# A softmax-branch unit moved between the last new values and the last outputs, and the mixed values taken in three pieces

## The chip, the cores and the metric

The kernel runs on all 8 cores of one Trainium2 chip. The cores form two dies, 0 to 3 and 4 to 7. Every core computes the whole layer for its own 64 of the 512 output tokens; no core waits for another. The metric is the device time in microseconds (us) of the slowest core.

## The reference

One layer of a hybrid decoder, cut to what matters here (B is 1, 528 tokens with 16 meta tokens ahead, width 1024):

```python
h = rmsnorm(h_res, norm1_g)
proj = h @ w_in                      # queries, keys, values of both branches, gates
y_a = fox_attention(fq, fk, fv, log_f) @ w_branch_a      # softmax branch, 8 heads of 64
o_b = gated_delta_rule(gq, gk, gv, beta, g)              # recurrent branch, 8 heads of 128
o_b = rmsnorm(o_b, gdn_norm_g) * silu(gz)
y_b = o_b @ w_branch_b
mixed = gates[0] * y_a + gates[1] * y_b
h_res = h_res + mixed @ w_out
h = rmsnorm(h_res, norm2_g)
up = causal_dwconv(h @ w_up, ffn_conv_w)                 # 1024 -> 2 x 2816
out = h_res + (silu(u_gate) * u_val) @ w_down            # 2816 -> 1024
```

All is float32. The delta rule is a scan over chunks of tokens, and its state passes from chunk to chunk.

## The kernel before

The activations lie with channels on the partitions and tokens along the row. From the end of the window stage on, each core carries only its 66 own tokens (64 and 2 for the convolution). Weights come as units of 128 x 1024 values (512 KB), in the order in which they are used, on one queue that SyncE (SP) fills: `ring` has 6 places, and the buffers of finished stages (`score_mem`, `key_mem`, `m_mem`, `v_mem`, `merge_mem`, three `late` buffers) serve as further places (LOADS, L237 to L248). SP issues the loads in one fixed order and waits ahead of each until its place is free; the waits for the three `late` buffers are written out at L617 to L626 (old keys read, last new values computed, both raw outputs taken by ScalarE).

The program of each engine is a fixed list, and engines are tied by semaphores. Stages around the change, on TensorE:

- The scan (L1026 to L1098). CHAINS has 12 entries, 6 chunks by 2 halves of 4 heads. For each entry TensorE forms the old values under the keys (`seen_by_keys`, L1042), turns the next keys and values (L1031), computes the growth of the state (`growth`, L1071) or, for the last chunk, `outputs` (L1083, L1084), and `new_values` (L1058) into bank 6 or 7. ScalarE copies the new values to `u_new` (L1492), and growth or outputs of that entry wait for the copy. In the loop, entry n's new values come after entry n-1's growth or outputs. So at the end TensorE runs outputs(10), new_values(11), outputs(11), with nothing between the last two.
- The post stage, first part (L1110 to L1129): the softmax branch `y_a` in 4 units "a", each 2 blocks of 4 tiles by `post_block` (L1101), into banks 4 and 5. Between them stand the sums of the normalisation of `o_b`: before unit 1, the squares' sums (L1116, 8 products, waiting for `o_sq`); before unit 3, the spread of the roots over the partitions (L1122), which waits for ScalarE's root (L1502) and VectorE's reciprocal and two products (L1988, L1993).
- Second part (L1132 to L1134): `y_b` in 8 units "b" of 8 tiles into banks 2 and 3. VectorE waits for unit 3, then for unit 7 (L2009), multiplies 4 blocks by the gate (L2010) and adds the other branch (L2013); this gives `mixed` in two halves.
- Third part (L1135 to L1138): TensorE waits for both halves of `mixed` (L1135), then runs 8 units "out" (`mixed @ w_out`) into banks 0 and 1.
- The MLP (L1186): 44 units "up" (L1163) and 22 "down" (L1176) in 11 groups, the units "down" following three groups behind; VectorE convolves each group (L2041, L2044, L2046).

A tile of 128 columns is either multiplied whole or as two column tiles of 64 (`tiles_of_block`, L55); a float32 product shows as two MATMUL records, each with its LDWEIGHTS. An "a" unit has 32 records, a "b" or "out" unit 26.

Of the kernel before, what the change touches and what calls it, by code (L numbers as in the profile page):

```python
# [17 lines left out]
ALU = mybir.AluOpType  # L18
# [11 lines left out]
KD = D // P  # L30
EPS = 1e-6
FOX_HEADS, FOX_DIM = 8, 64
FOX_BLOCKS = FOX_HEADS * FOX_DIM // P
HEADS, DH = 8, 128
HH = HEADS // 2
# [11 lines left out]
BANK_BLOCKS = 4  # L47
# [70 lines left out]
LAST_UP = [MLP.index(("up", (g + 1) * GROUP_UNITS - 1)) for g in range(GROUPS)]  # L118
POST = ([("a", n) for n in range(A_UNITS)] + [("b", j) for j in range(KD)] + [("out", j) for j in range(KD)] + MLP)
HALO = 4  # L120
RING = 6
# [152 lines left out]
def build_trunk(nc, x_t, w_small, w_units, params, consts, selects, mask, tri, tri_solved, out_t):  # L274
    ctx = ExitStack()
    with ctx:
# [436 lines left out]
        def _(pe):  # L713
# [361 lines left out]
            def outputs(n):  # L1075
# [9 lines left out]
                mm.then_inc(sem("o_done"), 1)  # L1085

            for which in range(2):
                turn_block(0, which)
            for n in range(len(CHAINS) + 1):
                if n < len(CHAINS) and CHAINS[n][0]:  # L1090
                    seen_by_keys(n)
                if n + 1 < len(CHAINS):
                    for which in range(2):
                        turn_block(n + 1, which)
                if n:
                    (growth if CHAINS[n - 1][0] < NT - 1 else outputs)(n - 1)
                if n < len(CHAINS):
                    new_values(n)  # L1098


            def post_block(unit, bank, j, x, tiles=KD, at=0):  # L1101

                for k in range(tiles):
                    for cols in COLUMN_TILES if tiles < KD else tiles_of_block(j, k):
                        mm = nc.tensor.matmul(ps[cols, bank, j * OWN:(j + 1) * OWN], unit_tile(unit, at + k)[:, cols],  # L1105
                                              x[:, k * OWN:(k + 1) * OWN], start=(k == 0), stop=(k == tiles - 1))
                return mm


            pe.wait_ge(sem("vk_taken"), 2 * len(CHAINS))  # L1110
            for n in range(A_UNITS):
                if n == 1:

# [4 lines left out]
                if n == 3:  # L1118

                    for half in range(2):  # L1120
                        pe.wait_ge(sem("o_normed"), 4 + half)
                        nc.tensor.matmul(own_pair(0)[:, half, :], ones[0:OWN, :], own_halves(own_root)[0:OWN, half, :],  # L1122
                                         start=True, stop=True).then_inc(sem("o_sum"), 1)
                wait_loaded(pe, ("a", n))
                for side in range(2):
                    j = 2 * n + side
                    mm = post_block(("a", n), 4 + j // BANK_BLOCKS, j % BANK_BLOCKS, fox_o_flat, FOX_BLOCKS,
                                    side * FOX_BLOCKS)
                mm.then_inc(UNIT_USED, 1)  # L1129
            pe.wait_ge(sem("pads"), 2)  # L1130
            pe.wait_ge(sem("ob"), 2)
            for j in range(KD):  # L1132
                wait_loaded(pe, ("b", j))
                post_block(("b", j), 2 + j // BANK_BLOCKS, j % BANK_BLOCKS, ob_flat).then_inc(UNIT_USED, 1)  # L1134
            pe.wait_ge(sem("mixed"), 2)  # L1135
            for j in range(KD):
# [387 lines left out]
        def _(dve):  # L1524
# [481 lines left out]
            dve.wait_ge(sem("gated"), 1)  # L2006
            for half in range(2):
                blocks = slice(half * HH, (half + 1) * HH)
                dve.wait_ge(UNIT_USED, USED_NO[("b", (half + 1) * HH - 1)])  # L2009
                nc.vector.tensor_tensor(flat(gate[1][:, blocks, :]), flat(gate[1][:, blocks, :]),  # L2010
                                        ps[:, 2 + half, 0:HH * OWN], ALU.mult).then_inc(sem("gated"), 1)
                dve.wait_ge(sem("gated"), half + 2)
                nc.vector.tensor_tensor(mixed[:, blocks, :], gate[0][:, blocks, :], gate[1][:, blocks, :], ALU.add  # L2013
                                        ).then_inc(sem("mixed"), 1)
# [185 lines left out]
```

## Time and profile before

| | |
|---|---|
| median of 3 runs | 435.88 us |
| lowest, highest | 432.89, 436.61 us |
| the profiled execution's own time | 434.55 us |
| its span on the slowest core (core 6) | 432.7 us |
| spans of the 8 cores | 426.5 to 432.7 us |
| mean granted TensorE clock of the 8 cores | 0.972 to 0.989 |
| busy share, core 6 | TensorE 94%, weight load 87%, VectorE 60%, ScalarE 32%, GpSimd 34% |
| weights read | 79.8 MB on SP's queue |

The profiled execution's own time is 1.85 us longer than the span of its slowest core. A granted clock of 1.00 is TensorE's upper level of 2.4 GHz, 0.50 is the lower, 1.2 GHz. In the trace "PE" is a matrix product, "PEld" its weight load; the number in brackets at the end of a row is the idle time before it, and what ended it.

### The profile page before, as it was taken

To read this page: it belongs to the slowest core of one execution; us is meant where nothing else is said; L and a number is where in the kernel's file an instruction comes from. 1 tells how busy PE (TensorE), PEld (TensorE's weight loads), DVE (VectorE), ACT (ScalarE), POOL (GpSimd) and SP (SyncE) were. 2 spreads that over 40 slices of the span, in tenths; PEclk is the share of its full clock that TensorE was granted. 3 is DMA by queue.
4 is the path that set the end of the run, shared out by engine and by line. 5 is a ranking of instruction groups with operands and counts; after the bars stand their busy time and mean duration, and the time that the engine had idled before them with its cause. 6 is when DMAs were issued, how large, how long until landed. Compare 5 with 4: busy or idle time off the path is not lost.

```text
span 432.7 us, 12862 instructions; the slowest of 8 cores (426.5 to 432.7 us)
## 1 busy us (share of the span) xinstructions
PE 407.9 (94%) x5646; PEld 374.9 (87%) x5646; DVE 261.4 (60%) x489; ACT 138.4 (32%) x247; POOL 148.2 (34%) x219
## 2 busy tenths in 40 slices
PE   4899989899989899999999999999999999999996
PEld 3699979889989799999999778899989899877772
DVE  6897789848563837374676987699812114424422
ACT  4757432554244241142431478411120010000000
POOL 5373333223218999898982900000000000000000
PEclk9999998999999999999999999999969999999998
DMA  8961263515362516545254820799199999999800
GB/s 223 318 234 50 88 255 96 198 53 197 79 214 69 197 48 232 161 147 196 102 202 166 220 59 3 260 320 318 47 364 328 334 332 325 321 334 342 281 3 26
DMA packets 32517, 83.75 MB, mean 194 GB/s; under 512 B 12445, under 2 KB 12445, under 8 KB 32461
## 3 DMA queue, kind: packets, MB, share of 16 engines
q1 hardware_dynamic: 25952, 79.83, 54.9%
q10 hardware_dynamic: 5965, 1.23, 1.6%
q0 software_dynamic: 544, 1.87, 1.5%
q8 instruction: 45, 0.74, 0.7%
q14 instruction: 11, 0.09, 0.1%
HBM read 81.56 MB, written 1.36 MB: 192 GB/s over the span
## 4 chain that ended last, share of the span: by engine, by line
PE 70%; DVE 16%; ACT 4%; issue 4%; POOL 2%; DMA 2%; ACTq 0%; SPq 0%; DVEq 0%; POOLq 0%
PE ps L719 19%; PE ps L1163 13%; PE ps L1105 7%; PE ps L798 6%; PE ps L1176 5%; DVE conv_out L1691 3%; PE ps L1031 2%; PE ps L1058 2%; PE ps L1071 2%; PE ps L1042 2%; PE ps L881 2%; DMA x_in<-in_x_t 2%; DVE k_c L1703 1%; POOL inv_t L694 1%; PE ps L728 1%
## 5 line engine op out<-in xcount | busy, mean ns | idle before, releaser
L719 PE MATMUL ps<-h_hi,w_hi 128*128 128x268 f32 (+1 forms) x384 | 83.9, 300 | 3.3 <-DVE conv_out L1691 1.9
L719 PE MATMUL ps<-h_hi,w_lo 128*128 128x268 f32 (+1 forms) x384 | 79.9, 290 | 0.0
L719 PE MATMUL ps<-h_lo,w_hi 128*128 128x268 f32 (+1 forms) x384 | 79.8, 290 | 0.0
L654 POOL TENSOR_TENSOR w_lo<-ring,w_hi 128x256 fp32r<-128x256 f32 x68 | 52.9, 808 | 64.2 <-ACT w_hi L1206 63.8
L719 PEld LDWEIGHTS ps<-h_hi,w_hi 128*128 128x128 f32 x384 | 61.7, 194 | 6.3 <-issue 3.7
L719 PEld LDWEIGHTS ps<-h_hi,w_lo 128*128 128x128 f32 x384 | 61.4, 194 | 0.0
L719 PEld LDWEIGHTS ps<-h_lo,w_hi 128*128 128x128 f32 x384 | 61.2, 193 | 0.0
L1691 DVE SCALAR_TENSOR_TENSOR conv_out<-ps,prm,conv_out 128x528 f32<-128x528 f32 x48 | 36.8, 767 | 10.7 <-ACT conv_out L1282 9.5
L798 PE MATMUL ps<-h_own,ring 128*64 128x66 f32 (+1 forms) x1152 | 37.6, 226 | 0.0
L798 PEld LDWEIGHTS ps<-h_own,ring 128*64 128x64 f32 x1152 | 35.9, 140 | 1.7 <-issue 0.5
L1206 ACT CAST w_hi<-ring 128x1024 fp32r<-128x1024 f32 x24 | 25.0, 1042 | 33.9 <-PE ps L719 25.2
L1163 PEld LDWEIGHTS ps<-h_n,late 128*64 128x64 f32 (+1 forms) x638 | 27.4, 147 | 4.5 <-issue 3.6
L1163 PE MATMUL ps<-h_n,late 128*64 128x66 f32 (+1 forms) x638 | 28.4, 233 | 0.6 <-issue 0.6
L2046 DVE TENSOR_TENSOR ff_conv<-ps,prm 128x256 f32<-128x256 f32 x11 | 4.7, 425 | 34.6 <-PE ps L1163 34.6
L1516 ACT ACTIVATE ff_silu<-ff_conv 128x128 f32<-128x128 f32 x11 | 3.4, 310 | 66.0 <-DVE ff_conv L2044 66.0
L527 POOL TENSOR_TENSOR v_c<-v_c,fox_o 72x30 f32<-72x30 f32 (+14 forms) x30 | 19.3, 645 | 2.3
L527 POOL TENSOR_TENSOR work<-work,fox_o 72x30 f32<-72x30 f32 (+14 forms) x30 | 18.5, 616 | 2.4
L1492 ACT COPY u_new<-ps 88x512 f32<-88x512 f32 x12 | 7.0, 582 | 33.3 <-PE ps L1058 33.3
L1678 DVE TENSOR_TENSOR ps<-ps,factors 128x536 f32<-128x536 f32 x16 | 11.5, 718 | 9.6 <-PE ps L719 9.5
L523 POOL TENSOR_TENSOR fox_o<-v_c 72x30 f32<-72x30 f32 (+14 forms) x30 | 16.3, 544 | 2.5 <-POOL v_c L527 0.3
L523 POOL TENSOR_TENSOR fox_o<-work 72x30 f32<-72x30 f32 (+14 forms) x30 | 15.6, 520 | 2.9 <-POOL work L527 0.8
L1282 ACT ACTIVATE conv_out<-ps,prm 128x528 f32<-128x528 f32 x16 | 11.2, 699 | 13.9 <-DVE ps L1678 13.9
(310 smaller groups left out, 755.5 us busy)
## 6 DMA issues: line engine op xcount, KB each, us to landing
ring<-in_w_units SPq DMA_DIRECT2D x76, 512.0 KB, 6.0
late<-in_w_units SPq DMA_DIRECT2D x16, 1024.0 KB, 21.7
merge_mem<-in_w_units SPq DMA_DIRECT2D x6, 1024.0 KB, 22.3
score_mem<-in_w_units SPq DMA_DIRECT2D x4, 1024.0 KB, 13.8
m_mem<-in_w_units SPq DMA_DIRECT2D x4, 1024.0 KB, 18.2
v_mem<-in_w_units SPq DMA_DIRECT2D x2, 1536.0 KB, 21.0
x_in<-in_x_t SPq DMA_DIRECT2D x4, 528.0 KB, 9.2
key_mem<-in_w_units SPq DMA_DIRECT2D x2, 1024.0 KB, 15.8
```

The lines of the kernel that those rows point to most:

```text
L523: ops.tensor_tensor(product, b[:, 0:j, j:j + 1].broadcast_to([LANES, j, cols]), b[:, j:j + 1, j + 1:].broadcast_to([LANES, j, cols]), ALU.mult
L527: ops.tensor_tensor(rest, rest, product, ALU.subtract).then_inc(sem(f"solved{half}"), 1)
L654: nc.gpsimd.tensor_tensor(w_lo[:, u % 2, at], ring[:, slot, at], w_hi[:, u % 2, at].bitcast(F32), ALU.subtract).then_inc(sem("w_lo"), 1)
L719: mm = nc.tensor.matmul(out[:, half, :], a(s, k), x[:, k, HALO - halo + half * HL:HALO + (half + 1) * HL], start=start and n == 0, stop=st ...
L798: mm = nc.tensor.matmul(out[cols, :], unit_tile(unit, at + k)[:, cols], x[:, k, :], start=(k == 0), stop=(k == tiles - 1))
L1105: mm = nc.tensor.matmul(ps[cols, bank, j * OWN:(j + 1) * OWN], unit_tile(unit, at + k)[:, cols], x[:, k * OWN:(k + 1) * OWN], start=(k == ...
L1163: mm = nc.tensor.matmul(ps[cols, 2 + g % 2, j * WIDE:j * WIDE + OWN], unit_tile(MLP[m], kk * blocks + j)[:, cols], x[:, k * OWN:(k + 1) * ...
L1176: mm = nc.tensor.matmul(ps[rows, 4, :], ff_u[:, n, :], w, start=(n == 0), stop=(n == FF_BLOCKS - 1))
L1206: nc.scalar.copy(w_hi[:, u % 2, :], ring[:, slot, :]).then_inc(sem("w_hi"), 1)
L1282: nc.scalar.activation(halves(conv_out[:, b % 2, :]), wide_pair(UNIT_PAIR[u])[:, :, HALO:], ACT.Copy, scale=param("gdn_taps", b * GDN_TAPS ...
L1678: nc.vector.tensor_tensor(there, out, factor, ALU.mult).then_inc(sem("scaled"), 1)
L1691: nc.vector.scalar_tensor_tensor(halves(conv_out[:, b % 2, :]), src, tap, halves(conv_out[:, b % 2, :]), ALU.mult, ALU.add).then_inc(sem(" ...
```

## The change

- The products of unit 0 of the softmax branch are issued inside the last turn of the scan loop, between new_values(11) and outputs(11), after the wait for the last keys and values taken (`vk_taken`), which moves with it. `post_block` is defined earlier, and a helper `branch_a` holds a unit's loop. The squares' sums (L1116) now stand before unit 2, so one unit still lies between outputs(11) and them; the spread of the roots (L1122) stays before unit 3, so that only unit 2 lies between the sums and the spread, where units 1 and 2 did.
- `mixed` comes in three pieces: blocks 0 to 3, 4 to 6, and 7. Unit 7 of "b" writes bank 6 instead of bank 3, so that VectorE can read blocks 4 to 6 in bank 3 while TensorE writes block 7.
- TensorE waits for two pieces before the first "out" unit, and for the third inside that unit, ahead of its tile 7.

```diff
+MIXED_BLOCKS = (slice(0, HH), slice(HH, KD - 1), slice(KD - 1, KD))
+BRANCH_B_AT = [(2 + j // HH, j % HH) for j in range(KD - 1)] + [(6, 0)]
...
+            def post_block(unit, bank, j, x, tiles=KD, at=0):
+
+                for k in range(tiles):
+                    if unit == ("out", 0) and k == MIXED_BLOCKS[-1].start:
+                        pe.wait_ge(sem("mixed"), len(MIXED_BLOCKS))
...
+            def branch_a(n):
+
+                wait_loaded(pe, ("a", n))
+                for side in range(2):
+                    j = 2 * n + side
+                    mm = post_block(("a", n), 4 + j // BANK_BLOCKS, j % BANK_BLOCKS, fox_o_flat, FOX_BLOCKS,
+                                    side * FOX_BLOCKS)
+                mm.then_inc(UNIT_USED, 1)
...
+                if n == len(CHAINS):
+
+                    pe.wait_ge(sem("vk_taken"), 2 * len(CHAINS))
+                    branch_a(0)
                 if n:
                     (growth if CHAINS[n - 1][0] < NT - 1 else outputs)(n - 1)
...
-            pe.wait_ge(sem("vk_taken"), 2 * len(CHAINS))
-            for n in range(A_UNITS):
-                if n == 1:
+            for n in range(1, A_UNITS):
+                if n == 2:
 
                     pe.wait_ge(sem("o_sq"), 2)
...
+                branch_a(n)
             pe.wait_ge(sem("pads"), 2)
             pe.wait_ge(sem("ob"), 2)
             for j in range(KD):
                 wait_loaded(pe, ("b", j))
-                post_block(("b", j), 2 + j // BANK_BLOCKS, j % BANK_BLOCKS, ob_flat).then_inc(UNIT_USED, 1)
-            pe.wait_ge(sem("mixed"), 2)
+                post_block(("b", j), *BRANCH_B_AT[j], ob_flat).then_inc(UNIT_USED, 1)
+            pe.wait_ge(sem("mixed"), len(MIXED_BLOCKS) - 1)
...
-            for half in range(2):
-                blocks = slice(half * HH, (half + 1) * HH)
-                dve.wait_ge(UNIT_USED, USED_NO[("b", (half + 1) * HH - 1)])
+            for n, blocks in enumerate(MIXED_BLOCKS):
+                bank, at = BRANCH_B_AT[blocks.start]
+                dve.wait_ge(UNIT_USED, USED_NO[("b", blocks.stop - 1)])
                 nc.vector.tensor_tensor(flat(gate[1][:, blocks, :]), flat(gate[1][:, blocks, :]),
-                                        ps[:, 2 + half, 0:HH * OWN], ALU.mult).then_inc(sem("gated"), 1)
-                dve.wait_ge(sem("gated"), half + 2)
+                                        ps[:, bank, at * OWN:(at + blocks.stop - blocks.start) * OWN], ALU.mult
+                                        ).then_inc(sem("gated"), 1)
+                dve.wait_ge(sem("gated"), n + 2)
```

## Rows read from the trace of the kernel before

**Rows 1.** The page of core 6: busy time; the instruction queue (packets, MB, share).

```profile
PE 407.9 (94%) x5646; PEld 374.9 (87%) x5646; DVE 261.4 (60%) x489; ACT 138.4 (32%) x247; POOL 148.2 (34%) x219
...
q8 instruction: 45, 0.74, 0.7%
```

**Rows 2.** Spans and mean granted clock of five of the eight cores.

```profile
core 0: 430.2 us, clock 0.989
...
core 2: 430.3 us, clock 0.978
...
core 5: 432.5 us, clock 0.980
core 6: 432.7 us, clock 0.972
core 7: 430.2 us, clock 0.978
```

**Rows 3.** Timeline, core 4, 310 to 321 us: start, us, engine, line, what [idle before].

```profile
310.69 1.06 PE L1058 MATMUL ps<-resid,inv_t 96*88 96x128 f32 x8
...
312.42 0.44 PE L1083 MATMUL ps<-q_g,state 128*128 128x66 f32 x2 [0.67 <-ACT u_new L1492]
...
314.35 1.16 PE L1105 MATMUL ps<-fox_o,ring 128*64 128x66 f32 x32
...
315.44 1.12 PE L1116 MATMUL ps<-ones,own_sq 128*66 128x1 f32 x16
...
316.49 2.10 PE L1105 MATMUL ps<-fox_o,ring 128*64 128x66 f32 x64
...
317.13 0.77 DVE L1993 TENSOR_TENSOR own_root<-cst,r_rows 66x264 f32<-66x264 f32 x2
...
318.51 1.16 PE L1122 MATMUL ps<-own_root,ones 66*128 66x264 f32 x4
...
320.59 2.97 PE L1105 MATMUL ps<-ob,ring 128*64 128x66 f32 x52
```

**Rows 4.** Timeline, core 6: the last new values and the first "b" unit.

```profile
313.13 1.06 PE L1058 MATMUL ps<-resid,inv_t 96*88 96x128 f32 x8
...
326.14 2.98 PE L1105 MATMUL ps<-ob,ring 128*64 128x66 f32 x52
```

**Rows 5.** Windows, core 6, then core 5: stretch, engines' busy time, clock, DMA share, GB/s.

```profile
317.00:323.80 6.80, 6.80 (x108) 6.66 (x106) 1.91 (x8) 0.96 (x3) 0.00 (x0) 0.50 1.03 347
...
330.00:408.00 78.00, 77.00 (x1399) 67.43 (x1400) 24.39 (x59) 4.92 (x12) 0.00 (x0) 1.00 1.00 332
...
316.70:323.50 6.80, 6.80 (x108) 6.66 (x108) 1.91 (x8) 0.99 (x3) 0.00 (x0) 0.50 1.03 311
...
340.60:344.00 3.40, 3.40 (x46) 3.28 (x44) 0.00 (x0) 0.00 (x0) 0.00 (x0) 0.50 0.98 357
```

**Rows 6.** Timeline, core 6: VectorE and TensorE from the "b" units to the first "out".

```profile
326.35 0.70 DVE L2004 TENSOR_TENSOR gate<-gate,ps 128x528 f32<-128x528 f32 x1 [0.67 <-PE ps L1105]
...
337.57 0.43 DVE L2010 TENSOR_TENSOR gate<-gate,ps 128x264 f32<-128x264 f32 x1 [4.64 <-PE ps L1105]
338.04 0.43 DVE L2013 TENSOR_TENSOR mixed<-gate 128x264 f32<-128x264 f32 x1
338.52 5.83 PE L1105 MATMUL ps<-mixed,m_mem 128*64 128x66 f32 x104 [1.00 <-DVE mixed L2013]
```

**Rows 7.** Timeline, core 7: a break inside the first "b" unit.

```profile
317.57 1.16 PE L1105 MATMUL ps<-fox_o,ring 128*64 128x66 f32 x32
...
323.81 0.51 PE L1105 MATMUL ps<-ob,ring 128*64 128x66 f32 x11
...
324.87 2.68 PE L1105 MATMUL ps<-ob,ring 128*64 128x66 f32 x41 [0.55 <-issue]
```

**Rows 8.** Timeline: a break inside an "up" unit late in the MLP, core 4, core 6.

```profile
403.84 0.98 PE L1163 MATMUL ps<-h_n,late 128*64 128x66 f32 x26
406.33 1.33 PE L1163 MATMUL ps<-h_n,late 128*64 128x66 f32 x38 [1.51 <-issue]
...
411.56 1.53 PE L1163 MATMUL ps<-h_n,late 128*64 128x66 f32 x38 [0.64 <-issue]
```

More of the change, by code:

```diff
@@ L1085, in outputs @@
                 mm.then_inc(sem("o_done"), 1)
+            def post_block(unit, bank, j, x, tiles=KD, at=0):
+                for k in range(tiles):
+                    if unit == ("out", 0) and k == MIXED_BLOCKS[-1].start:
+                        pe.wait_ge(sem("mixed"), len(MIXED_BLOCKS))
+                    for cols in COLUMN_TILES if tiles < KD else tiles_of_block(j, k):
+                        mm = nc.tensor.matmul(ps[cols, bank, j * OWN:(j + 1) * OWN], unit_tile(unit, at + k)[:, cols],
+                                              x[:, k * OWN:(k + 1) * OWN], start=(k == 0), stop=(k == tiles - 1))
+                return mm
+            def branch_a(n):
[5 more added lines that the diff above has]
+                mm.then_inc(UNIT_USED, 1)
             for which in range(2):
@@ L1098, in _ @@
                     new_values(n)
[L1101 to L1107, printed above, removed]
-            pe.wait_ge(sem("vk_taken"), 2 * len(CHAINS))
-            for n in range(A_UNITS):
-                if n == 1:
+            for n in range(1, A_UNITS):
+                if n == 2:
                     pe.wait_ge(sem("o_sq"), 2)
@@ L1123, in _ @@
                                          start=True, stop=True).then_inc(sem("o_sum"), 1)
[L1124 to L1129, printed above, removed]
+                branch_a(n)
             pe.wait_ge(sem("pads"), 2)
```

## The prediction

> **What bounds the kernel now.** I read the page first: the matrix engine is busy 94% of the span and its weight load 87%, the next engine 60% [rows 1]. So the end is set by the order of TensorE's own work and by the few places where it stands still. Then the list of cores: the time is that of the slowest, and cores 5 and 6 at 432.5 and 432.7 us stand some 2.4 us above the next ones, at 430.3 and 430.2 [rows 2]. Then the timeline of the scan's end and of the post stage, core by core, and the windows with the granted clock. The reader is to see three kinds of loss there.
>
> First, two idle stretches, alike on all 8 cores. After new_values(11) TensorE waits 0.67 us for ScalarE's copy before outputs(11) [rows 3], and after the last "b" unit 1.00 us for VectorE's second half of `mixed` [rows 6].
>
> Second, the clock. On core 6 the granted clock is 0.50, the 1.2 GHz level, from 317.0 to 323.8 us, with TensorE busy all the while, and on core 5 from 316.7 to 323.5 [rows 5]; core 2 has the same. What the engine did before the fall: the scan's last products, the 0.67 us of idleness, the slow 66-column outputs. Cores 0, 1, 3, 4 and 7 had the same idleness and kept the 2.4 GHz level. From new_values(11) to the first "b" unit core 6 takes 326.14 - 313.13 = 13.01 us [rows 4], core 4 takes 320.59 - 310.69 = 9.90 us [rows 3]; the fall costs 3.1 us. Core 5 falls a second time, 340.6 to 344.0 [rows 5], just after the 1.00 us of idleness: half of 3.4 is 1.7 us more. Three cores of 8 fell at the first place, one at the second.
>
> Third, short breaks inside a unit, where no semaphore is waited for. On core 7 the first "b" unit stops after 11 records for 0.55 us [rows 7]; cores 0 and 3 show the same at the same record. In the late "up" units six cores stop after 26 records of one unit, core 4 for 1.51 us, core 6 for 0.64 [rows 8]. I read these as TensorE out of instructions: the instruction queue moved 45 packets of 0.74 MB / 45 = 16 KB [rows 1], and from the start of unit 0 of "a" (317.57) to that break lie 32 + 16 + 64 + 4 + 32 + 11 = 159 recorded products and as many weight loads, 318 instructions. With 2 x 5646 records in 45 packets, a packet holds some 251, so the block before the break began near the end of unit 0 (318 - 251 = 67 records after its start), at about 318.6. All this happens while the 16 DMA engines are full (share 1.00, 332 GB/s [rows 5]). The Trainium skill ("Runtime: NRT & Kernel Launch", Instruction fetch mechanics) says that an engine refills in blocks of 256 instructions of 16 KiB while it runs the one before, and that crossing a boundary is "mostly hidden". By that rule the breaks would cost next to nothing, and the sum below would lose the two terms of its part (5); the packet size agrees with the page, but the 0.55 us of the trace doesn't agree with "hidden" while the weights stream.
>
> **The change part by part.** The sum is made for the profiled execution: span 432.7, own time 434.55 us.
>
> (1) Unit 0 of "a" into the idleness. A unit takes 315.44 - 314.35 = 1.09 us of issue [rows 3]. Before, outputs(11) start 312.42 - 310.69 = 1.73 us after new_values(11), whose 8 products at 0.11 us each take 0.88. Now outputs start at 0.88 + 1.09 = 1.97, 0.24 later, and the 1.09 us of unit 0 is gone behind them: 1.09 - 0.24 = -0.85 us. ScalarE's copy (0.58 us) is hidden by the unit. Behind the moved wait (`vk_taken`) stands only work that had to wait for it anyway, and VectorE's last take lies before new_values(11) ends; 0 us. outputs(11) come 0.24 us later, so that ScalarE's `o_raw` does too, and SP's loads into the third `late` buffer, which wait for it, with the ring behind them. These pass behind the earlier `late` loads, 5 MB, at 332 GB/s some 15 us of transfers; cost 0, and at the worst the delay itself, 0.24 us.
>
> (2) The sums and the spread come nearer to each other. Now only unit 2 (1.0 us) covers ScalarE's root, the reciprocal and the two products. The sums start at 315.44 and their successor at 316.49; the first half of the product is ready at 317.13 + 0.38 = 317.51, 1.02 us after, plus some 0.05 for the signal; unit 2 ends at 1.0 [rows 3]. I take a new wait of +0.1 us (bounds 0 and +0.5, the latter if both halves of the product must be late; the 2.10 us of two units hid it before).
>
> (3) `mixed` in three pieces. A VectorE operation of 528 columns takes 0.70 us and of 264 takes 0.43 [rows 6]: 0.16 us and 1.02 ns a column. So a piece of 3 blocks (198) costs 2 x 0.36 and one of 66 costs 2 x 0.23. With the 0.04 us between steps seen in the rows, piece 2 is ready 0.86 us after unit 6, while unit 7 takes some 1.4 (a like row has 4 units' 104 records in 5.83 us [rows 6]): ready 0.5 us early. Piece 3 is ready 0.05 + 0.23 + 0.04 + 0.23 + 0.05 = 0.60 us after unit 7, and the first "out" unit has 24 of its 26 records, 1.3 us, ahead of the new wait. Both waits vanish: -1.00 us (bounds -1.00 and -0.4, if the wait were as long as piece 3). The two added VectorE operations cost 2 x 0.16 us beside TensorE's work; behind them VectorE has only the residual, some 5 us later. A bank of its own for block 7 costs nothing: bank 6 was last read by ScalarE's copy of half 0, long before.
>
> Sum of the structure: -0.85 + 0.1 - 1.0 = -1.75 us on every core.
>
> (4) The clock. With no idleness between the scan's end and unit 1, the stretch ahead of the falls has more products in it than any that fell. I expect neither fall. That is -3.1 us on cores 2 and 6 and -4.8 on core 5. Bounds: 0 (the falls stay) and those values.
>
> (5) The instruction breaks. I take the next block to be asked for when TensorE enters the one before. That point, near the end of unit 0 in the old order, falls by the count of instructions near the end of outputs(11) in the new one, some 1.0 us earlier in time, while the first "b" unit comes only 0.75 us earlier: the block lasts 0.25 us longer, against 0.55 missing. I take -0.25 us on cores 0, 3 and 7 (bounds 0 and -0.55). The counter-term: the weights flow at the DMA engines' full rate from 313 to about 410 us whatever TensorE does [rows 5], so their end stays where it is, and each core now reaches the late units some 2 us earlier, still in the full stream. Core 4, the earliest, lost 1.51 us there, core 6 0.64 [rows 8], cores 0 and 7 nothing. I take +0.5 us for cores 0, 3, 6 and 7 (bounds 0 and +1.1).
>
> Per core then: core 0 and 7, 430.2 - 1.75 - 0.25 + 0.5 = 428.7; core 2, 430.3 - 1.75 - 3.1 + 0.5 = 426.0; core 5, 432.5 - 1.75 - 4.8 + 0.5 = 426.5; core 6, 432.7 - 1.75 - 3.1 + 0.5 = 428.4 [rows 2]. The slowest is 428.7, 4.0 us under 432.7, and the profiled execution would read 430.55. The median of the runs stands 1.33 us above the profiled one; I take the same difference off it: 435.88 - 4.0 = 431.9 us.
>
> **The rivals.**
>
> (A) Both idle stretches go and the half-clock stretches with them: 431.9 us, own range 429.5 to 433.5. For it: the falls come right behind the idleness. Against: five cores had the same idleness and no fall, so the fall may hang on something else.
>
> (B) The falls stay. The outputs and the one-column sums (16 records in 1.05 us) may be what lets the clock down, not the 0.67 us, and they stay. Then the slowest core still has its 3.1 us: 435.88 - 1.75 = 434.1 us. It decides if at least one of cores 0, 3, 6 and 7 still falls.
>
> (C) The gain is given back at the late units. Cores 0 and 7, freed of 1.75 us, run into the breaks that core 4 shows (1.51 us), and the falls' cores, having lost time, had been spared them: 431.9 + 1.5 + 1.5 = 434.9 us, if both a first and a second such break come.
>
> (D) Slower: instruction supply becomes the bound. From 324 to 408 us a core takes some 12 blocks, one in some 7 us. From asking to running core 7 took 324.87 - 318.6 = 6.3 us [rows 7]; a block that takes over 7 is late. If every block in the full stream lacked what this one did, and the two waits that let it catch up are gone, 12 x 0.55 = 6.6 us is added: 435.88 - 1.75 + 6.6 = 440.7 us. Above 0.15 us a block (1.75 / 12) the structure's gain is gone, above 0.5 a block it is over 1% slower. Against it: in 330 to 408 us core 6 was busy 77.0 of 78.0, 1.00 of which is the known wait [rows 5].
>
> **How the numbers follow.** A 0.62, B 0.20, C 0.12, D 0.04, and 0.02 for no gain at all. 1% of 435.88 is 4.4 us, about what a measurement of this kernel can tell from no change: the border is 431.5. A lies across it: 0.30 under, 0.32 over. B, C and no gain are within 1%, D is slower. So faster 0.32, same 0.64, slower 0.04. The range reaches from A's lower end to B's and C's upper: 429.3 to 435.5.
>
> **What would show it.** In the changed profile outputs(11) follow unit 0 with no idle time, and start some 1.97 us after new_values(11); from there to the first "b" unit 9.1 us instead of 9.9 on a core at full clock. The spread (L1122) shows a wait of 0.1 us or none. No idle time stands before the first "out" unit, nor inside it. No core shows a granted clock of 0.50 between 310 and 350 us; if two or more do, (4) is wrong and B holds. The first "b" unit isn't broken after 11 records; a break at another record instead would say that (5) only moved it. Cores 0 and 7 show a break of up to 1 us in the late "up" units. The forecast is wrong if the time is above 434 with no fall to be seen, or under 429.

## The result, and the profile after

| | before | changed |
|---|---|---|
| median of 20 runs each | 435.68 us | 433.23 us |
| lowest | 432.89 | 431.62 |
| ratio, 95% interval | | 0.9953, 0.9937 to 0.997 |
| profiled execution, slowest core | 432.7 | 431.3 |

The ratio leaves out the runs in which the cores of one die took over 1% longer than those of the other at a lower clock. The changed kernel is faster by 0.5%, some 2.05 us: the interval does not reach 1, and the gain is under the 1% that was named as the border. The forecast was 4.0 us.

The page of the changed kernel (core 7) answers to [rows 1]: TensorE's busy time is 6 us shorter, and one packet fewer came on the instruction queue. Much of the 6 us is the clock: core 6 had been at a granted clock of 0.50 for 6.8 us, and at 0.81 in a stretch that is shown below.

```profile
PE 401.7 (93%) x5646; PEld 366.9 (85%) x5646; DVE 260.0 (60%) x491; ACT 138.2 (32%) x247; POOL 146.4 (34%) x219
...
q8 instruction: 44, 0.72, 0.7%
```

The cores, to be read beside [rows 2]. The core that was last before (6) is now in the middle, and core 7, which had no fall to 0.50 near the moved unit to lose, is last.

```profile
core 0: 430.0 us, clock 0.992
core 1: 428.9 us, clock 0.996
core 2: 430.8 us, clock 0.991
core 3: 427.4 us, clock 0.989
core 4: 430.0 us, clock 0.992
core 5: 430.0 us, clock 1.000
core 6: 429.1 us, clock 1.000
core 7: 431.3 us, clock 0.998
```

One difference between the two profiles has nothing to do with the change. There is a third level of the granted clock, 0.81. Before, it stands on all 8 cores, for 9 to 16 us in all between 405 and 428 us; in the changed kernel's profile on cores 0 to 3 only. The means of [rows 2] held it already: a fall of 6.8 us to 0.50 takes 0.008 off a core's mean, and core 7, without one, stood at 0.978. The windows of core 7, before and then changed:

```profile
405.00:428.00 23.00, 21.39 (x366) 14.15 (x362) 7.93 (x19) 1.51 (x4) 0.00 (x0) 0.88 0.30 110
...
405.00:428.00 23.00, 20.53 (x384) 13.33 (x380) 8.08 (x21) 1.75 (x5) 0.00 (x0) 1.00 0.43 152
```

What it costs is seen on core 7 before. From one pair of late units to the next it is 411.46 - 408.22 = 3.24 us at 0.81 and 417.40 - 414.67 = 2.73 us at 1.00:

```profile
408.22 2.41 PE L1163 MATMUL ps<-h_n,late 128*64 128x66 f32 x64
...
411.46 2.41 PE L1163 MATMUL ps<-h_n,late 128*64 128x66 f32 x64
...
414.67 2.07 PE L1163 MATMUL ps<-h_n,late 128*64 128x66 f32 x64
...
417.40 2.07 PE L1163 MATMUL ps<-h_n,late 128*64 128x66 f32 x64
```

So what these two profiles say of the late units can't be compared as it stands. In the profiles of the experiments the level of 0.81 appears once more, on two cores of paced_4.

The timeline of core 0 around the moved unit, against [rows 3]. L1060 are the new values, L1096 the units of the post stage, L1085 the first product of the outputs, L1132 the sums, L1138 the spread of the roots.

```profile
314.99 1.06 PE L1060 MATMUL ps<-resid,inv_t 96*88 96x128 f32 x8
315.98 1.16 PE L1096 MATMUL ps<-fox_o,ring 128*64 128x66 f32 x32
...
317.06 0.44 PE L1085 MATMUL ps<-q_g,state 128*128 128x66 f32 x2
...
318.99 1.16 PE L1096 MATMUL ps<-fox_o,ring 128*64 128x66 f32 x32
...
320.08 1.12 PE L1132 MATMUL ps<-ones,own_sq 128*66 128x1 f32 x16
321.13 1.16 PE L1096 MATMUL ps<-fox_o,ring 128*64 128x66 f32 x32
...
322.25 1.16 PE L1138 MATMUL ps<-own_root,ones 66*128 66x264 f32 x4
...
324.33 2.98 PE L1096 MATMUL ps<-ob,ring 128*64 128x66 f32 x52
```

No row has an idle time in brackets any more. From the new values to the first "b" unit it is 324.33 - 314.99 = 9.34 us, and 9.33 or 9.34 on all 8 cores, where it was 9.90 at full clock and 13.0 on three cores with a fall [rows 3, 4]. Between the sums and the spread unit 2 alone takes 1.12 us, for some 1.0 without a wait (two units in a row take 2.02 us in [rows 3]), so 0.12 is read as the new wait.

VectorE's pieces on the same core, against [rows 6]: 0.36 and 0.37 us for three blocks, 0.22 and 0.23 for one. The first "out" unit starts while the last piece is still to come, without a gap. From the first "b" to the first "out" unit it is 11.46 us for 12.39.

```profile
334.35 0.36 DVE L2021 TENSOR_TENSOR gate<-gate,ps 128x198 f32<-128x198 f32 x1 [3.22 <-PE ps L1096]
334.74 0.37 DVE L2025 TENSOR_TENSOR mixed<-gate 128x198 f32<-128x198 f32 x1
335.79 5.83 PE L1096 MATMUL ps<-mixed,m_mem 128*64 128x66 f32 x104
335.89 0.22 DVE L2021 TENSOR_TENSOR gate<-gate,ps 128x66 f32<-128x66 f32 x1 [0.79 <-PE ps L1096]
336.15 0.23 DVE L2025 TENSOR_TENSOR mixed<-gate 128x66 f32<-128x66 f32 x1
```

So the order gives 0.56 + 0.93 = 1.49 us on every core. Then the breaks. The break after 11 records of the first "b" unit [rows 7] is on no core. One of 0.16 to 0.41 us stands in the third "out" unit of cores 2, 5 and 7, and the late ones [rows 8] are longer, which is in part the clock's doing, as will be seen. The timeline of core 7, where the "out" units are cut after 59 of their records:

```profile
336.13 3.25 PE L1096 MATMUL ps<-mixed,m_mem 128*64 128x66 f32 x59
339.79 2.84 PE L1096 MATMUL ps<-mixed,m_mem 128*64 128x66 f32 x45 [0.41 <-issue]
```

The timeline of core 4 in the last 30 us, where two units of L1174 are cut, after 26 and after 15 records:

```profile
406.17 0.98 PE L1174 MATMUL ps<-h_n,late 128*64 128x66 f32 x26
409.49 1.33 PE L1174 MATMUL ps<-h_n,late 128*64 128x66 f32 x38 [2.33 <-issue]
...
414.18 0.63 PE L1174 MATMUL ps<-h_n,late 128*64 128x66 f32 x15
415.86 1.62 PE L1174 MATMUL ps<-h_n,late 128*64 128x66 f32 x49 [1.05 <-issue]
```

The windows of core 4 show that the weights still stream while it stands, so its first late break falls into full DMA engines (the second, just before 415.86, doesn't: from 414.5 to 416 the DMA share is 0.00):

```profile
330.00:406.00 76.00, 75.42 (x1368) 65.44 (x1368) 24.27 (x60) 4.92 (x12) 0.00 (x0) 1.00 1.00 328
406.00:410.00 4.00, 1.67 (x45) 1.35 (x43) 1.99 (x5) 0.31 (x1) 0.00 (x0) 1.00 1.02 330
```

### The profile page after: what moved, and what is told of

Same layout as the page of the kernel before. It is cut to its first block, busy times and chain, and to the rows that moved or that the text cites. A ratio compares the mean times of both kernels' runs of the same rounds, so it can differ in the third digit from the quotient of the medians.

```text
span 431.3 us, 12864 instructions; the slowest of 8 cores (427.4 to 431.3 us)
## 1 busy us (share of the span) xinstructions
PE 401.7 (93%) x5646; PEld 366.9 (85%) x5646; DVE 260.0 (60%) x491; ACT 138.2 (32%) x247; POOL 146.4 (34%) x219
## 4 chain that ended last, share of the span: by engine, by line
PE 47%; POOL 21%; DVE 12%; DMA 8%; issue 7%; ACT 3%; SPq 1%; POOLq 0%; ACTq 0%; DVEq 0%
PE ps L1174 13%; POOL fox_o L525 8%; PE ps L1096 6%; PE ps L721 5%; PE ps L1187 4%; POOL v_c L529 4%; POOL w_lo L656 4%; POOL work L529 4%; DMA x_in<-in_x_t 3%; DVE conv_out L1702 3%; PE ps L1033 2%; PE ps L1060 2%; DMA sel_raw<-in_selects 2%; PE ps L1073 2%; PE ps L1044 2%
## 5 line engine op out<-in xcount | busy, mean ns | idle before, releaser
L721 PE MATMUL ps<-h_hi,w_hi 128*128 128x268 f32 (+1 forms) x384 | 83.0, 297 | 6.3 <-POOL w_lo L656 2.2
L721 PE MATMUL ps<-h_lo,w_hi 128*128 128x268 f32 (+1 forms) x384 | 78.7, 286 | 0.0
L721 PE MATMUL ps<-h_hi,w_lo 128*128 128x268 f32 (+1 forms) x384 | 78.6, 286 | 0.0
L656 POOL TENSOR_TENSOR w_lo<-ring,w_hi 128x256 fp32r<-128x256 f32 x68 | 51.5, 789 | 64.9 <-ACT w_hi L1217 61.8
L721 PEld LDWEIGHTS ps<-h_hi,w_hi 128*128 128x128 f32 x384 | 60.1, 189 | 10.5 <-issue 4.8
L721 PEld LDWEIGHTS ps<-h_lo,w_hi 128*128 128x128 f32 x384 | 60.1, 189 | 0.0
L721 PEld LDWEIGHTS ps<-h_hi,w_lo 128*128 128x128 f32 x384 | 60.0, 189 | 0.0
L1174 PEld LDWEIGHTS ps<-h_n,late 128*64 128x64 f32 (+1 forms) x638 | 26.8, 143 | 6.3 <-issue 5.4
L1174 PE MATMUL ps<-h_n,late 128*64 128x66 f32 (+1 forms) x638 | 28.1, 229 | 2.3 <-issue 2.3
L529 POOL TENSOR_TENSOR v_c<-v_c,fox_o 72x30 f32<-72x30 f32 (+14 forms) x30 | 18.0, 600 | 2.4
L525 POOL TENSOR_TENSOR fox_o<-work 72x30 f32<-72x30 f32 (+14 forms) x30 | 17.6, 585 | 2.9 <-POOL work L529 0.8
L529 POOL TENSOR_TENSOR work<-work,fox_o 72x30 f32<-72x30 f32 (+14 forms) x30 | 17.1, 569 | 2.4
```

The lines of the kernel that those rows point to most:

```text
L525: ops.tensor_tensor(product, b[:, 0:j, j:j + 1].broadcast_to([LANES, j, cols]), b[:, j:j + 1, j + 1:].broadcast_to([LANES, j, cols]), ALU.mult
L529: ops.tensor_tensor(rest, rest, product, ALU.subtract).then_inc(sem(f"solved{half}"), 1)
L656: nc.gpsimd.tensor_tensor(w_lo[:, u % 2, at], ring[:, slot, at], w_hi[:, u % 2, at].bitcast(F32), ALU.subtract).then_inc(sem("w_lo"), 1)
L721: mm = nc.tensor.matmul(out[:, half, :], a(s, k), x[:, k, HALO - halo + half * HL:HALO + (half + 1) * HL], start=start and n == 0, stop=st ...
L1174: mm = nc.tensor.matmul(ps[cols, 2 + g % 2, j * WIDE:j * WIDE + OWN], unit_tile(MLP[m], kk * blocks + j)[:, cols], x[:, k * OWN:(k + 1) * ...
```

## The experiments

Two questions: does the idle time let the clock down, and where does the rest of the gain go? Two numbers serve throughout. The *mean span* is the mean over the 8 cores and over the timed runs of one kernel on which its ratio rests, with its standard error; it is steadier than the slowest core, and is read against the kernel before in the same call (430.29 +- 0.13 us in the first, 429.50 +- 0.15 in the second, 430.37 +- 0.15 in the third, each on another chip). The *late breaks* are the idle times marked "issue" between TensorE's products after 390 us, summed per core, in the one profiled execution; the early ones are those from the first "b" unit to there. fill_idle and before_light are made from the kernel before, the others from the changed one; before_again and after_again are the two kernels once more. before_again, whose late units run at a granted clock of 1.00, has early breaks of 0.70 us a core and late ones of 1.31; the first profile of that kernel has 0.22 and 0.65.

### One part at a time

unit_only keeps the two halves of `mixed`:

```diff
-MIXED_BLOCKS = (slice(0, HH), slice(HH, KD - 1), slice(KD - 1, KD))
-BRANCH_B_AT = [(2 + j // HH, j % HH) for j in range(KD - 1)] + [(6, 0)]
+MIXED_BLOCKS = (slice(0, HH), slice(HH, KD))
+BRANCH_B_AT = [(2 + j // HH, j % HH) for j in range(KD)]
...
-                    if unit == ("out", 0) and k == MIXED_BLOCKS[-1].start:
-                        pe.wait_ge(sem("mixed"), len(MIXED_BLOCKS))
```

> Only the move of unit 0 of the softmax branch; mixed stays in two halves with its wait. Every theory: new_values(11) to the first b unit takes 9.34 us as in the changed kernel (9.90 before), the 1.00 us idle before the first out unit stays. Theory C (the idle time between the scan's last products lets the clock down): no core shows a granted clock of 0.50 between 310 and 325 us, one may still show it at 337 to 345 us. Rival C0 (the falls come from the slow outputs and one-column sums): about 3 cores of 8 still fall there. Theory S (instruction blocks come late while the weights stream, and an earlier TensorE waits longer for them in the late up units): breaks there of 0.5 to 1.5 us, ratio to before 0.997 to 0.999, less than the 0.56 us of structure plus the falls. Without S the ratio would be about 0.994 (0.56 us and 2 to 3 us of falls on the slowest core).

Measured: ratio 0.9977 (0.9953 to 1.0002), mean span 429.07 +- 0.27, 1.22 us under before. 9.34 us on all 8 cores, no granted clock of 0.50 between 310 and 350 us. The early breaks are 0.10 us a core (before_again 0.70), the late ones 1.93 (1.31).

mixed_only puts unit 0 back behind the outputs and its wait with it:

```diff
-                if n == len(CHAINS):
-                    pe.wait_ge(sem("vk_taken"), 2 * len(CHAINS))
-                    branch_a(0)
...
-            for n in range(1, A_UNITS):
-                if n == 2:
+            pe.wait_ge(sem("vk_taken"), 2 * len(CHAINS))
+            for n in range(A_UNITS):
+                if n == 1:
```

> Only mixed in three pieces with its last block in bank 6; unit 0 of the softmax branch stays behind the outputs and the 0.67 us idle stays. Every theory: first b unit to first out unit 11.46 us instead of 12.39. Theory C: about 3 cores of 8 still show the granted clock of 0.50 behind the 0.67 us idle, none at 337 to 345 us. Rival C0: the same here at the first place, and about one core in 8 at the second. Theory S: ratio 0.998 to 1.000, since the 0.93 us are partly given back in breaks of the late up units on the cores without a fall; without S 0.998.

Measured: ratio 1.0007 (0.9981 to 1.0032), mean span 430.06 +- 0.28, 0.23 us under before. The 0.93 us is there: five cores have 11.46 us from the first "b" to the first "out" unit, two others a break of 0.82 us inside that stretch, and core 1 takes 11.93 without a row that shows a break. Cores 2 and 3 fell to the lower clock after the 0.67 us idle; this is core 2's window:

```profile
316.50:323.30 6.80, 6.80 (x108) 6.66 (x106) 1.92 (x8) 0.96 (x3) 0.00 (x0) 0.50 1.04 361
```

Taking the second idle stretch away alone gives nothing that can be measured, and why is not shown. The breaks don't account for it: early and late ones are 0.74 and 1.29 us a core, before_again has 0.70 and 1.31, and in the profiled execution the stretch from the first "b" unit to the end is even 1.17 us shorter than in before_again. What the breaks do show is the other pair. With unit 0 moved, the early ones are 0.10 us where the second idle stretch is kept (unit_only) and 0.48 and 0.73 where it is gone as well (the two profiles of the changed kernel), so there it was time in which the instructions caught up.

### The idle time and the clock

fill_idle is the kernel before with work for nobody in both idle stretches:

```diff
+                if n == len(CHAINS):
+                    pe.wait_ge(sem("vk_taken"), 2 * len(CHAINS))
+                    for _ in range(4):
+                        nc.tensor.matmul(ps[:, 4, 0:P], const("ident"), const("ident"), start=True, stop=True)
                 if n:
...
+            for _ in range(4):
+                nc.tensor.matmul(ps[:, 6, 0:P], const("ident"), const("ident"), start=True, stop=True)
             pe.wait_ge(sem("mixed"), 2)
```

> The kernel before, with 4 products of the 128-column identity (8 records of 0.11 us) put into each of the two idle stretches, into banks that nobody reads then. Nothing is gained in order: new_values(11) to the first b unit 9.9 to 10.1 us on a core at full clock. Theory C: no core shows a granted clock of 0.50 between 310 and 350 us although the order is that of before, and the time is 1 to 2 us under before for it (ratio 0.996 to 0.999). Rival C0: 3 cores of 8 fall as before, ratio 1.000 to 1.001.

Measured: ratio 0.9987 (0.9959 to 1.0015), mean span 429.80 +- 0.28, 0.49 us under before; no fall on any core; 9.89 or 9.90 us to the first "b" unit. The order, the outputs and the one-column sums are those of before, and only the idleness is gone.

> The kernel before once more, for its own spread: ratio 1.000. For theory C the profile counts again: some 2 to 4 cores of 8 with a granted clock of 0.50 behind the 0.67 us idle. Mean over the 8 cores of the spans: with theory S some 1.0 to 2.5 us above the changed kernel's 428.5 us.

Measured: ratio 0.9988 (0.9964 to 1.0012), mean span 430.34 +- 0.23. No fall at the first place this time, which is under the 2 to 4 that were expected, and two at the second (cores 5 and 6).

So the profile of fill_idle alone, without a fall, proves little: the kernel before had none at the first place either in this call. The timed runs say more. The granted clock, averaged over the cores and over the runs of the ratio, is 0.9934 +- 0.0003 in 31 runs of the kernel before, 0.9936 +- 0.0003 in before_again and 0.9953 +- 0.0004 in fill_idle. The 0.0019 between fill_idle and the kernel before is 0.8 us of 430 at full clock.

One profile is little for a rare event, so all profiles of this study are counted together, 8 cores each. First place: the granted clock falls to 0.50 between 314 and 320 us. Second place: between 336 and 341 us.

| | first place | second place |
|---|---|---|
| idle stretch there | 9 of 40 cores | 7 of 40 cores |
| idle stretch filled or gone | 0 of 72 | 0 of 72 |

A fall at the first place costs 3.1 us, one at the second 1.7 or, in two cases of double length, 3.4. By these counts the falls cost a core (9 x 3.1 + 5 x 1.7 + 2 x 3.4) / 40 = 1.08 us on average. The profile that the prediction was made from, with three and one, was a rich one. Of the 72 places without idleness only the 8 of fill_idle keep the old order as well; in the others a unit or a piece was moved. Long breaks can do the same: in mixed_light, below, core 1 stands for 1.10 us inside the first "b" unit (its timeline) and is at the lower clock soon after (its windows). Core 7 there does the same behind one of 1.37 us, cores 2 and 6 with 1.37 and 1.92 us don't.

```profile
326.26 3.06 PE L1097 MATMUL ps<-ob,ring 128*64 128x66 f32 x41 [1.10 <-issue]
```

```profile
328.40:331.80 3.40, 3.40 (x47) 3.27 (x42) 0.00 (x0) 0.00 (x0) 0.00 (x0) 0.50 1.00 329
```

### The breaks and the weight stream

The light kernels load only half of each unit into places that already held post-stage weights. They leave out that half of the weights, so the later products are not the reference's.

```diff
-                sp.dma_start(there, w_units[at:at + len(units)].rearrange("u p w -> p u w")
+                w = UNIT // 2 if LAST_THERE[n] and LAST_THERE[n][0] in POST else UNIT
+                sp.dma_start(there[:, :, 0:w], w_units[at:at + len(units), :, 0:w].rearrange("u p w -> p u w")
```

before_light:

> The kernel before, in which every load of the post stage into a place that already held post-stage weights brings only the first half of each unit (256 KB for 512; the other half of the place keeps old weights, so later products use wrong values). All waits and instructions stay. Theory S: the DMA share falls well under 1 from some 340 us on, the instruction blocks come early, and no break above 0.3 us is left in the late up units; first b unit to the end 104 to 105.5 us (105.95 to 107.5 before). Rival S0 (the breaks come from something else in the late units): breaks of 0.5 to 1.5 us stay.

after_light:

> The changed kernel with the same halved loads (the same part of the weights left out). Theory S: no break above 0.3 us in the late up units where the changed kernel has 0.8 to 2.3, first b unit to the end 103 to 104.5 us, and against before_light the full structure of 1.49 us is kept, plus what the falls cost. Rival S0: breaks stay as in the changed kernel, and the distance to before_light is the 2.05 us of the full kernels or less.

| | ratio to before (95%) | mean span, us | late breaks, us a core |
|---|---|---|---|
| before_light | 0.9964 (0.9942 to 0.9986) | 427.61 +- 0.22 | 0.00 |
| after_light | 0.9886 (0.9860 to 0.9912) | 424.80 +- 0.15 | 0.00 |
| after_again | 0.9960 (0.9940 to 0.9980) | 427.38 +- 0.16 | 1.58 |

> The changed kernel once more beside the others: ratio 0.995 to 0.996 to before. Theory C: again no granted clock of 0.50 between 310 and 350 us on any core. Theory S: breaks of 0.5 to 2.5 us in the late up units on most cores.

With half the loads the change is worth 427.61 - 424.80 = 2.81 +- 0.27 us of mean span and 432.69 - 429.01 = 3.7 us of median time. With the full loads it is 429.50 - 427.38 = 2.12 +- 0.21 us of mean span. The 0.69 us between them is two of its standard errors (0.34), so it is likely and not certain. The breaks of the profiles agree with it. Early and late together they go from 2.01 us a core (before_again) to 2.31 (after_again) with full loads, and from 0.63 to 0.19 with half. Structure, falls and breaks then make 1.49 + 1.08 - 0.30 = 2.27 us with full loads and 1.49 + 1.08 + 0.44 = 3.01 with half, both within the error. In after_again one core fell to the lower clock late, at 411 us, behind a break of 2.06 us; one core each of unit_only and mixed_only did so too, and six other cores with late breaks of 2.06 to 2.35 us didn't. The windows of core 0 of after_light show half-empty DMA engines (0.53, where they were full):

```profile
345.00:408.00 63.00, 62.80 (x1169) 53.30 (x1170) 24.22 (x59) 4.81 (x12) 0.00 (x0) 1.00 0.53 174
```

Its timeline shows late units that run through; "x64" are the 64 records of two whole units, which core 4 above broke after 26:

```profile
405.58 2.04 PE L1175 MATMUL ps<-h_n,late 128*64 128x66 f32 x64
407.44 1.03 PE L1188 MATMUL ps<-late,ff_u 128*64 128x512 f32 x4
408.30 2.04 PE L1175 MATMUL ps<-h_n,late 128*64 128x66 f32 x64
```

Are these breaks late instructions? Three things in the traces answer it. First the place. fill_idle has 8 more product records in each idle stretch, and its breaks come that many records sooner: the one in the first "b" unit, behind the first stretch, after 3 records for 11, the late one, behind both, after 10 for 26. The timeline of its core 1:

```profile
323.78 0.28 PE L1109 MATMUL ps<-ob,ring 128*64 128x66 f32 x3
324.84 2.91 PE L1109 MATMUL ps<-ob,ring 128*64 128x66 f32 x49 [0.78 <-issue]
...
409.66 0.51 PE L1169 MATMUL ps<-h_n,late 128*64 128x66 f32 x10
411.85 1.79 PE L1169 MATMUL ps<-h_n,late 128*64 128x66 f32 x54 [1.67 <-issue]
```

So a break stands at a count of instructions, not at a piece of work. Second, ahead of the first product after each of the 188 breaks in the 14 profiles, a packet of queue q8 (44 or 45 of them carry the instructions of TensorE) starts 2.2 to 3.7 us earlier, in 168 cases at most 2.8; at a time picked at random this holds for one in eleven. Third, the delay of that packet. TensorE enters a block 395 products before its last one and the next block 125 products later. The next q8 packet starts, counted from the first product of the block:

| | us, mean of 8 cores | lowest, highest |
|---|---|---|
| before_again | 4.20 | 3.43, 4.87 |
| after_again | 4.30 | 3.49, 5.02 |
| before_light | 0.49 | 0.33, 0.93 |
| after_light | 0.65 | 0.28, 1.06 |

The block itself lasts 5.4 us at a clock of 1.00. With half the loads the packet starts almost at once, and there is time; with the full loads 4.3 and some 2.3 us make more than 5.4, and TensorE stands still. At 0.81 the same block lasts 6.0 us (core 0 before, which has no break there), so a slower clock hides part of the wait; that goes with the short late breaks of the first profile. The Trainium skill ("Runtime: NRT & Kernel Launch", Instruction fetch mechanics) has a block of 256 instructions fetched while the one before runs; the spacing of 125 products with their weight loads, 250 records, agrees.

That the late breaks grow with the moved unit shows in their number. One block further, 145 products before the end, 13 of 32 cores of after, after_again, unit_only and paced_4 have a second late break, and none of 32 in before, before_again, mixed_only and fill_idle: with the unit moved, TensorE is earlier against a stream that ends when it did.

The same loads with one part of the change each:

> Only mixed in three pieces, with the halved loads of before_light (half of each unit's weights left out of every load into a place that already held post-stage weights). Theory S: what mixed_only lost in breaks it keeps here. Mean span of the cores against before_light, both read as distance to the kernel before: mixed_only moved it by -0.23 us of its 0.93; here it should stand 0.9 to 1.3 us further under before than the 1.89 us of before_light, and ratio to before 0.993 to 0.995 against 0.9964. Rival S0 (the piecewise mixed costs something itself): it stands 0.2 us under before_light, ratio 0.996.

Measured: ratio 0.9920 (0.9893 to 0.9947), mean span 427.28 +- 0.45 (five runs), 3.09 us under before, so 1.20 further than before_light's 1.89. Three cores fell at the first place, which is untouched here.

> Only the move of unit 0, with the halved loads (the same weights left out). Theories C and S: mean span 1.0 to 1.6 us under that of before_light (0.56 of structure and about 0.6 for falls that every fifth core had), ratio 0.992 to 0.994, and no granted clock of 0.50 between 310 and 325 us. Rival C0: falls there on about one core in five, and 0.56 us only.

Measured: ratio 0.9903 (0.9878 to 0.9929), mean span 426.67 +- 0.19, 3.70 under before, 1.81 further than before_light. No fall at the first place, two at the second, which still has its idle time.

The parts give 1.20 +- 0.54 and 1.81 +- 0.36 us in the light form, where they gave 0.23 +- 0.31 and 1.22 +- 0.30 in the full one. Their sum, 3.01, is about the 2.81 of both together. Each part alone is within two standard errors of its full form, so this supports the reading and doesn't prove it.

### Fewer instructions in the late units

```diff
-HALVED_GROUPS = 3
+HALVED_GROUPS = 1
```

> The changed kernel with HALVED_GROUPS 1 for 3: in the third- and second-last up groups some tiles are multiplied whole, with 56 records for 64 in every two units, at 2.59 us for 1.87. Theory S: the blocks of instructions last longer there, the breaks shrink from 0.8 to 2.3 us to under 0.5, so the 4 x 0.72 = 2.9 us of slower products are half repaid: ratio to before 0.997 to 1.000, against 0.995 of the changed kernel. Rival S0: breaks stay, and the time is the full 2.9 us over the changed kernel, ratio 1.002.

Measured: ratio 0.9963 (0.9940 to 0.9987), mean span 428.11 +- 0.15, 0.73 us over after_again. No late break on any core: the block that lasted 5.4 us lasts 7.06 here. The timeline of core 0: two units now take 56 records and 2.59 us to the next row, and none is cut.

```profile
405.35 2.76 PE L1174 MATMUL ps<-h_n,late 128*64 128x66 f32 x56
407.94 1.03 PE L1187 MATMUL ps<-late,ff_u 128*64 128x512 f32 x4
408.80 2.76 PE L1174 MATMUL ps<-h_n,late 128*64 128x66 f32 x56
```

Of the 4 x 0.72 = 2.9 us of slower products 2.2 are repaid in the mean span, more than the half that was expected, and all in the median time (432.46 us, after_again 432.63). Both kernels are equal within the interval: the faster order of products was paid for in breaks.

### The depth of the weight queue

```diff
+                if n >= PACE_FROM:
+                    before = LOADS[n - 2][1][-1]
+                    wait_loaded(sp, before)
                 if n:
                     load_units(n, at)
```

PACE_FROM is the first load of the post stage; paced_4 has 4 for 2.

> The changed kernel with one more wait in SP's list: a post-stage load is issued only when the load two before it has landed, so that at most two loads (2 MB) stand in the queue at a time instead of some seven (20 us). Theory Q (a block of instructions waits behind the weight transfers that are queued ahead of it): breaks in the late up units fall from 1 to 3 us a core to under 0.5, mean span 1 us or more under the changed kernel, ratio to before 0.992 to 0.994. Rival Q0 (it waits only for its share of busy DMA engines, however deep the queue): breaks stay as in the changed kernel and the ratio stays at 0.995 to 0.996, or is worse where weights come late.

Measured: ratio 1.0077 (1.0051 to 1.0103), mean span 432.75 +- 0.44. The early breaks are gone on all cores, the late ones are 0.94 us a core, and now weights come late: in the profiled core TensorE waits 7.8 us for them. Its list of waits, 320 to 437 us (L1191 "down", L1178 "up"; total, times, longest):

```profile
PE ps L1191 <- DMA late<-in_w_units: 3.7, 2, 2.2
PE ps L1191 <- DMA ring<-in_w_units: 2.8, 3, 1.2
PE ps L1178 <- DMA late<-in_w_units: 1.3, 1, 1.3
```

> The same with at most four loads in the queue. Theory Q: breaks shrink by about half, ratio 0.993 to 0.995. Rival Q0: no difference to the changed kernel, ratio 0.995 to 0.996.

Measured: ratio 0.9952 (0.9935 to 0.9970), mean span 428.25 +- 0.13, 2.12 under before, exactly as after_again. Seven of 8 cores have no early break (0.11 us a core for 0.73 in after_again), but the late ones are 1.82. Four loads in the queue help the early breaks and not the late ones. Measured as above, the next packet starts 4.5 us behind the first product of the block with at most four loads, as in after_again (4.3), and 2.3 us with at most two. With two, only 2 of 8 cores break at the first late place, by 0.20 and 0.67 us, where all 8 of after_again do; six break one block later, where the weights, being late, still stream. So the packet's delay does depend on the depth, but only at a depth at which the weights come late. No version of the study is faster than the changed kernel.

## Why the prediction was right, and where it was not

The sign, the range (429.3 to 435.5) and "within 1%" held. The size did not: 4.0 us forecast, 2.05 measured. By its steps:

- **Part (1) and (2), -0.75 us:** measured -0.56. The mechanism is as described, two terms were mis-sized. outputs(11) start 317.06 - 314.99 = 2.07 us after the new values for 1.97, because unit 0 starts 0.99 us after them and not 0.88. And the unit that is gone behind them gave back 2.02 - 1.12 = 0.90 us, not 0.99 (1.09 less the wait of 0.1).
- **Part (3), -1.00 us:** measured -0.93, and VectorE's times to 0.01 us. Both waits vanished.
- **Part (4), the clock:** the mechanism held. Over all profiles it is 16 falls in 80 places with an idle stretch and none in 144 without, although the outputs and the sums are there in all of them, and in the timed runs fill_idle, with the old order, has a higher mean clock than the kernel before. That puts rival B out. But its worth was read from one execution that had more falls than most: as a mean over the 8 cores the forecast holds (3 x 3.1 + 1.7) / 8 = 1.38 us, the counts give 1.08.
- **The level of 0.81.** The prediction names three kinds of loss and misses this fourth one, which was in its profile on all 8 cores. The late breaks of that profile were small in part because of it.
- **Part (5), first term, -0.25 us on three cores:** the break in the first "b" unit went, but it only moved. The "out" units have breaks of 0.16 to 0.41 us on three cores in the first profile of the changed kernel and of 0.44 to 0.98 us on four cores in after_again, and the early breaks of after_again are 0.73 us a core for 0.70 in before_again.
- **Part (5), counter-term, +0.5 us with +1.1 as its bound:** the cause is as named (TensorE comes earlier into a stream that ends when it did). The size per core was off: cores 0, 6 and 7 had 0, 0.64 and 0 us of late breaks and now have 1.57, 3.38 and 1.91, beyond the bound. Part of this is the clock, 0.81 before and 1.00 now on cores 6 and 7. At 1.00 in both, the late breaks grow by 0.27 us a core (before_again to after_again, on two chips) and by 0.62 (to unit_only, in the same call). The part also names four cores, and the sums put the +0.5 on cores 2 and 5 too, which changes nothing on the slowest.
- **The carry-over to the median.** This is the term that was mis-sized most. The 4.0 us between the slowest cores of one execution, two of which stood 2.4 us above the rest, was taken as that of all runs. The same sums, as a mean over the 8 cores, give 2.84 us; 2.12 +- 0.21 was measured. Most of the 0.7 us between these is the structure (1.49 for 1.75) and the falls (1.08 for 1.38); the other 1.2 us of the forecast is this step.

So the outcome lies between rivals A and C: the falls went, and something was given back in the late units. Rival D did not come. The 0.93 us of mixed_only that is worth nothing by itself is not explained.

What stays open: no trace shows the moment at which TensorE asks for a block; it is read from the light kernels, where the packet starts 0.3 to 1.1 us behind a block's first product. What brings the level of 0.81 was not tried. And the half-load kernels leave out part of the weights, so their times are not those of a whole layer.

## What to carry to other kernels

Before comparing two profiles late in a kernel, compare their granted clocks there: a slower clock hides waits. An idle stretch on the critical engine can be somebody's reserve: before taking it out, look for short breaks marked "issue" at fixed records, and ask what catches up in it. A gain ahead of a saturated transfer stage moves the engine against a stream that does not move with it, so test the change with that stream halved to see what it is worth without it. And when a loss appears on some cores only, count it over many cores and runs before pricing it from the slowest one.

## What the runs showed of the hardware

- An idle time of 0.67 us between products let the granted clock fall from 1.00 to 0.50 (2.4 to 1.2 GHz) on 9 of 40 cores, for 6.8 us; one of 1.00 us did on 7 of 40, for 3.4 or 6.8 us. With eight products on an identity in each place, at 0.11 us each, 8 of 8 cores had no fall, and the mean granted clock of the timed runs rose from 0.9934 to 0.9953.
- A third level of the granted clock, 0.81, stood for 9 to 17 us in all behind 405 us on 12 of the 16 cores of the two first profiles, after more than 60 us at 1.00, and on 2 of the 96 cores of the others.
- Breaks of 0.15 to 2.35 us came inside units at fixed counts of instructions, 250 records apart in the late units. The next instruction packet started 4.2 to 4.3 us (means of 8 cores) behind a block's first product while the weights kept the DMA engines at a share of 1.00, and 0.5 to 0.65 us behind it at a share near 0.5. From the start of a packet to the first product after a break it was at least 2.2 us. The second late break of core 4 stood while the DMA share was 0.00: its packet had been delayed before.
- With at most two loads of 1 MB or so in the queue the DMA share of the slowest core was 0.85 from 330 to 408 us, for 0.99 in the changed kernel: a queue that shallow doesn't keep the engines full.

```profile
330.00:408.00 78.00, 78.00 (x1440) 67.76 (x1441) 26.55 (x66) 5.23 (x13) 0.00 (x0) 1.00 0.85 277
```
